# Attention stages of a three-layer block: stick units multiply pairs of keys, two-softmax units are normalised by two engines, rotary rows are written by two copies

**Trace summary.** The page is one execution under the profiler, slowest core; times in us unless marked ns, Lnnn a source line. Parts: engine busy times, 40 slices in busy tenths (PEclk is TensorE's granted clock), DMA queues, the critical chain, the costliest instruction groups (busy, mean ns, idle before and its releaser), DMA issues. The chain is left out here.

```text
span 2180.9 us, 34180 instructions
## 1 busy us (share of the span) xinstructions
PE 2094.5 (96%) x12670; PEld 1685.7 (77%) x12670; DVE 1203.5 (55%) x1934; ACT 858.4 (39%) x1347; POOL 976.4 (45%) x518
## 2 busy tenths in 40 slices
PE   8998899999999999999899999999998899999998
PEld 6667867788888888788668888888785578888887
DVE  5367437877427761461564777711596635777511
ACT  4454234333223332432664333323325643333332
POOL 5233013444534444386634444444565634444442
PEclk9999999999999999999999999999999999999999
DMA  5220012333332333243103333333331013333332
GB/s 153 61 60 22 9 52 78 88 100 100 106 87 88 96 97 101 76 135 97 40 1 97 87 96 96 90 101 97 99 94 52 11 39 89 96 96 96 93 95 91
DMA packets 344730, 177.91 MB, mean 82 GB/s; under 512 B 19756, under 2 KB 341671, under 8 KB 344495
## 3 DMA queue, kind: packets, MB, share of 16 engines
q1 hardware_dynamic: 343964, 174.22, 28.0%
q10 hardware_dynamic: 370, 2.20, 0.3%
q0 software_dynamic: 288, 0.03, 0.0%
HBM read 174.29 MB, written 2.13 MB: 81 GB/s over the span
## 5 line engine op out<-in xcount | busy, mean ns | idle before, releaser
L320 POOL TENSOR_TENSOR wlo<-raw,whi 128x1024 fp32r<-128x1024 f32 (+3 forms) x345 | 784.5, 2277 | 1046.7 <-ACT whi L1012 596.2
L333 PE MATMUL banks<-xhi,whi 128*128 128x512 f32 x1656 | 649.7, 392 | 2.5 <-DVE cb L1193 1.3
L335 PE MATMUL banks<-xhi,wlo 128*128 128x512 f32 x1656 | 645.2, 390 | 0.0
L334 PE MATMUL banks<-xlo,whi 128*128 128x512 f32 x1656 | 645.0, 389 | 0.0
L333 PEld LDWEIGHTS banks<-xhi,whi 128*128 128x128 f32 x1656 | 311.4, 188 | 71.0 <-issue 5.5
L335 PEld LDWEIGHTS banks<-xhi,wlo 128*128 128x128 f32 x1656 | 311.2, 188 | 65.4
L334 PEld LDWEIGHTS banks<-xlo,whi 128*128 128x128 f32 x1656 | 311.4, 188 | 64.0 <-issue 0.5
L1117 ACT ACTIVATE cb<-banks,conv 128x512 f32<-128x512 f32 x152 | 117.9, 778 | 440.1 <-DVE banks L1182 440.0
L1012 ACT ACTIVATE whi<-raw 128x1024 fp32r<-128x1024 f32 (+2 forms) x208 | 204.8, 989 | 178.2 <-DMA raw<-in_ffn_w_out_dram 74.9
L334 PE MATMUL banks<-glo,whi 128*128 128x512 f32 x608 | 236.5, 389 | 0.0
L333 PE MATMUL banks<-ghi,whi 128*128 128x512 f32 x608 | 236.5, 389 | 0.0
(11 more groups left out here) (477 smaller groups left out, 2499.5 us busy)
## 6 DMA issues: line engine op xcount, KB each, us to landing
raw<-in_ffn_w_in_dram SPq DMA_DIRECT2D x88, 512.0 KB, 3.9
raw<-in_w_ffn_up_dram SPq DMA_DIRECT2D x64, 512.0 KB, 4.1
raw<-in_w_ffn_down_dram SPq DMA_DIRECT2D x32, 512.0 KB, 3.8
raw<-in_ev_w_in_dram SPq DMA_DIRECT2D x25, 512.0 KB, 4.0
raw<-in_ffn_w_out_dram SPq DMA_DIRECT2D x32, 384.0 KB, 3.6
raw<-in_ffn_w_out_dram SPq DMA_DIRECT2D x32, 320.0 KB, 3.2
raw<-in_od_w_in_dram SPq DMA_DIRECT2D x19, 512.0 KB, 3.8
raw<-in_w_in_dram SPq DMA_DIRECT2D x16, 512.0 KB, 3.9
```

The lines of the kernel that those rows point to most:

```text
L320: return pool.tensor_tensor(wlo[c][:, 0:n, :], raw[b][:, 0:n, :], whi[c][:, 0:n, :].bitcast(F32), ALU.subtract)
L333: pe.matmul(acc, whi[b][:, k, :], hi(k), start=first and k == 0, stop=False)
L334: pe.matmul(acc, whi[b][:, k, :], lo(k), start=False, stop=False)
L335: mm = pe.matmul(acc, wlo[b][:, k, :], hi(k), start=False, stop=last and k == n - 1)
```

**Timings so far.**

| what | us |
|---|---|
| median of 3 runs (2181.12 to 2187.94) | 2183.58 |
| the profiled execution: its own time | 2182.67 |
| the profiled execution: span in the profile | 2180.9 |
| TensorE matmul busy | 2094.5 (96%) |
| VectorE busy | 1203.5 (55%) |
| GpSimd busy | 976.4 (45%) |
| ScalarE busy | 858.4 (39%) |
| granted TensorE clock, mean of the span | 0.993 |

**Task.**

```python
def stick_breaking_attention(q, k, v):          # per block of 128 queries
    z = jnp.einsum('bqhd,bkhd->bhqk', qb, k) * scale
    log1m = jnp.where(mask, jax.nn.log_sigmoid(-z), 0.0)
    after = lax.cumsum(log1m, axis=3, reverse=True) - log1m
    a = jnp.where(mask, jnp.exp(jax.nn.log_sigmoid(z) + after), 0.0)
    return jnp.einsum('bhqk,bkhd->bqhd', a, v)
    ...
# fox_attention and dsa_attention: p = softmax(s + bias); o = p @ v
# diff_attention:                  p = softmax(s1) - lam * softmax(s2); o = p @ v
```

**Modification.** A stick unit first multiplies neighbouring keys' sigmoid(-z) into pairs (`twice`, VectorE), and the running products go over `w/2` pairs. GpSimd multiplies the even keys' weights by their odd neighbour's sigmoid(-z) (`carried`), and then all weights by the running product of the later pairs, one instruction for each head. Of a unit of two softmaxes, GpSimd normalises the first head and VectorE the second. The rotary rows are written by two copies, each for all four tiles, at steps 9 and 10.

```diff
         def rotary(self, dve, u):
-            if not 0 <= u < 8:
+            if not 0 <= u < 2:
                 return
-            m, p0 = u // 2, u % 2 * HD
-            dve.wait_ge(self.taken.h, m + 1)
-            dve.tensor_copy(self.dk[p0:p0 + ROT, m, :], self.shared[KR_AT:KR_AT + ROT, :]).then_inc(self.keyed.h, 1)
+            p0 = u * HD
+            dve.wait_ge(self.taken.h, NT)
+            rows_ = self.shared[KR_AT:KR_AT + ROT, :].rearrange("p (o n) -> p o n", o=1).broadcast_to([ROT, NT, S])
+            dve.tensor_copy(self.dk[p0:p0 + ROT, :, :], rows_).then_inc(self.keyed.h, 1)
...
-            rest = [sb(ctx, f"rest{i}", [P, 2, S]) for i in range(2)] if sticks else None
+            rest = [sb(ctx, f"rest{i}", [P, 2, S // 2]) for i in range(2)] if sticks else None
+            twice = [sb(ctx, f"twice{i}", [P, 2, S // 2]) for i in range(2)] if sticks else None
...
                     if x.sticking:
+                        wait_ready(pool, u)
+                        carried.by(pool.tensor_tensor(e[:, :, 0:w:2], e[:, :, 0:w:2], sm[u % 2][:, :, 1:w:2], ALU.mult))
                         pool.wait_ge(scanned.h, sticks.index(u) + 1)
-                        normed.by(pool.tensor_tensor(e[:, :, 0:w - 1], e[:, :, 0:w - 1], rest[u % 2][:, :, 1:w], ALU.mult))
+                        pool.wait_ge(carried.h, sticks.index(u) + 1)
+                        for g in range(2):
+                            y = e[:, g, 0:w - 2].rearrange("p (j t) -> p j t", t=2)
+                            z = rest[u % 2][:, g, 1:w // 2].rearrange("p (j o) -> p j o", o=1).broadcast_to([P, w // 2 - 1, 2])
+                            ins = pool.tensor_tensor(y, y, z, ALU.mult)
+                        normed.by(ins)
...
                         pool.wait_ge(inved.h, softs.index(u) + 1)
-                        for g in range(2):
-                            ins = pool.tensor_scalar(e[:, g, 0:w], e[:, g, 0:w], mx[u % 4][:, 2, g:g + 1], None, ALU.mult)
-                        normed.by(ins)
+                        normed.by(pool.tensor_scalar(e[:, 0, 0:w], e[:, 0, 0:w], mx[u % 4][:, 2, 0:1], None, ALU.mult))
...
                         if early and not x.sticking:
-                            pe.wait_ge(early.keyed.h, 2 * (softs.index(i) // NT) + 2)
+                            pe.wait_ge(early.keyed.h, 2)
...
                     if early:
-                        early.rotary(dve, i - SUM)
+                        early.rotary(dve, i - SUM - NT)
...
+                            h = w // 2
+                            doubled.by(dve.tensor_tensor(twice[u % 2][:, :, 0:h], sm[u % 2][:, :, 0:w:2], sm[u % 2][:, :, 1:w:2], ALU.mult))
+                            dve.wait_ge(doubled.h, sticks.index(u) + 1)
                             for g in range(2):
-                                back = sm[u % 2][:, g, 0:w][:, ::-1]
-                                ins = dve.tensor_tensor_scan(rest[u % 2][:, g, 0:w][:, ::-1], back, back, 1.0, ALU.mult, ALU.min)
+                                back = twice[u % 2][:, g, 0:h][:, ::-1]
+                                ins = dve.tensor_tensor_scan(rest[u % 2][:, g, 0:h][:, ::-1], back, back, 1.0, ALU.mult, ALU.min)
                             scanned.by(ins)
                         else:
                             dve.wait_ge(exped.h, softs.index(u) + 1)
                             inved.by(dve.reciprocal(mx[u % 4][:, 2, :], mx[u % 4][:, 1, :]))
+                            if not x.paired:
+                                e = ex[u % 4][:, 1, 0:w]
+                                dve.wait_ge(inved.h, softs.index(u) + 1)
+                                second.by(dve.tensor_scalar(e, e, mx[u % 4][:, 2, 1:2], None, ALU.mult))
```

More of the change, by code:

```diff
@@ L1309, in attend @@
         SETS, TURN, COPY, SUM = 2, 3, 4, 5
-        scored, readied, stuck, barred, exped, inved, scanned, normed, halved, merged, flipped, ptaken, weighed, otaken = (
-            sig(n) for n in ("scored", "readied", "stuck", "barred", "exped", "inved", "scanned", "normed", "halved", "merged", "flipped", "ptaken",
+        scored, readied, second, stuck, carried, doubled, barred, exped, inved, scanned, normed, halved, merged, flipped, ptaken, weighed, otaken = (
+            sig(n) for n in ("scored", "readied", "second", "stuck", "carried", "doubled", "barred", "exped", "inved", "scanned", "normed", "halved", "merged", "flipped", "ptaken",
                              "weighed", "otaken"))
@@ L1316, in attend @@
         whole_ = [u for u in range(U) if not units[u].paired]
+        lone = [u for u in whole_ if not units[u].sticking]
         MORE = (8, 12) if pairs else (2, 14)
@@ L1347, in wait_weights @@
                 eng.wait_ge(normed.h, whole_.index(u) + 1)
+                if not units[u].sticking:
+                    eng.wait_ge(second.h, lone.index(u) + 1)
         with ExitStack() as ctx:
@@ L1451, in _ @@
                             if i >= 2 and units[i - 2].sticking:
-                                dve.wait_ge(scanned.h, sticks.index(i - 2) + 1)
+                                dve.wait_ge(carried.h, sticks.index(i - 2) + 1)
                             elif i >= 2:
@@ L1514, in _ @@
                             if n >= 2:
-                                act.wait_ge(scanned.h, n - 1)
+                                act.wait_ge(doubled.h, n - 1)
+                                act.wait_ge(carried.h, n - 1)
                             z = banks[:, b0:b0 + 2, 0:w]
```

**After the run.** The edit hardly moved the run time (+0.24%).

The changed kernel takes 2190.47 us (median of 13 runs, 2185.28 to 2194.41) against 2185.43 us (13 runs) of the kernel before on the same chip: a ratio of 1.0024, 95% interval 1.0016 to 1.0032, which is 3.5 to 7.0 us slower.

What follows compares the result with a forecast made beforehand. The prediction took VectorE's and GpSimd's summed instructions to bound the stick stage; 12 - 4 + 1, about +9 us, gave 2193 us, between 2178 and 2204.

Steps and rivals of the forecast that it cites:

- hinder each other: Stick units: VectorE reading two SBUF operands and GpSimd hold one resource in turn; a unit takes about 3.5 us.
- the stick units at +12 us: Stick units: the summed instructions of VectorE and GpSimd grow by about 12 us, almost all on the path.
- the odd layer's softmax units at -4: Odd layer's softmax units: halving GpSimd's work gains 4 us, as VectorE's new multiplication waits where GpSimd already runs.
- the even layer at +1: Even layer's attention: VectorE, busier at 32.5 of 43 us against GpSimd's 29.8, gets more work, +1 us.
- The largest chance, 0.62: Whole kernel: slower by over 0.3%, chance 0.62; within 0.3% had 0.25 and faster by over 0.3% had 0.13.
- The scans and pair products: Stick units, VectorE: scans fall from about 1.56 to 0.91 us a unit, -10 us; pair products about 0.5, +8 us.
- instead of 15: Stick units, GpSimd: three instructions of about 320 elements replace one of 640, 2.23 us instead of 1.31, +15 us.
- 6 at most before TensorE binds: Odd layer's softmax units: halving GpSimd's work can give at most about 6 us, then TensorE sets the time.
- The 1 us expected back from fewer rotary copies: Stick units, VectorE: writing the rotary rows with fewer copies gives perhaps 1 us back.

**Why the prediction was right in direction, and which term was too large.**

The main cause of the measured outcome is the pair products of the stick units: with them alone the kernel took 2190.48 us against 2184.90, ratio 1.0032 (1.0022 to 1.0043). They halve the length of VectorE's scans but add a strided multiplication on GpSimd and a pair product on VectorE. Leaving out only GpSimd's added multiplication shortened the stick units' stretch from 68.1 to 57.8 us, below the 59.1 us of the kernel before.

The prediction read from the old trace that VectorE and GpSimd hinder each other in the stick units, and that their common time would grow by about 12 us. The direction and the mechanism held. In the changed kernel VectorE shows 39.0 us for pair products and scans that need about 21.6 us undisturbed. When GpSimd's added multiplication was replaced by a fill of the same total time that reads no SBUF, the stretch fell from 68.1 to 63.2 us, and the pair products and scans inside such fills kept their undisturbed durations. The Trainium skill's page "SBUF — State Buffer", section "SBUF: two separate sides", describes this: GpSimd and VectorE share a pair of ports that one instruction locks for its whole length, and a VectorE instruction with two SBUF inputs contends only with a GpSimd instruction that reads SBUF. The trace and the fill agree, except that starts and ends of such instructions overlap (69 us of them in 68.1, below).

Term by term, the forecast put the stick units at +12 us, the odd layer's softmax units at -4 and the even layer at +1, +9 in all. The three stretches measured +9.0, -5.4 and +0.6. The largest chance, 0.62, went to a kernel slower by over 0.3%; the 0.24% measured (0.16 to 0.32%) fall within 0.3%, which had 0.25.

The step that was mis-sized is the stick units' +12 us, "almost all" of it on the path: the stretch grew by 9.0 us (7.3 with the stick part alone). Two errors in it partly cancel, so that 12 came as near to 9 as it did is in part luck. The first is a price. At the shortest duration seen for each width, the two engines' contending instructions come to about 54 us before (21.0 of multiplications, 24.6 of scans, 3.3 of copies, 4.7 of splits) and to about 69 us after (40.6, 21.6, 2.4 and 4.7). That is 16 us more and not 12. The scans and pair products came as priced; GpSimd's multiplications grew by about 20 us instead of 15, since the added one was taken at 0.75 us a unit, as for contiguous elements. It showed 18.6 us for 16 units, 1.16 us each with the time in which it is itself held up.

The second error is to count the whole sum as time. After the change 69 us of such instructions lie in a stretch of 68.1 us, in which both engines also wait for others, so their starts and ends overlap. Counted from the traces, the time in which at least one of them was under way is 51.9 us of 59.1 before and 61.2 us of 68.1 after. This grew by 9.3 us, as much as the stretch, and about 7 us of the stretch were free of them in both kernels. So the growth of that time did lie on the path, but the sum of durations was too large a measure of it.

Nor is exclusion all that the added multiplication costs: 5.4 of its 10.3 us stayed with the equally long fill, which excludes nobody. ScalarE's next sigmoids waited 8.5 us for that fill, and the granted clock was lower than without the multiplication, 0.86 against 0.94. What each of the two makes stays open.

The gain in the odd layer's softmax units was put at 4 us, with the fear that VectorE would wait for a GpSimd that already ran, and at 6 at most before TensorE binds; the row that this was read from (46 us, TensorE busy 38.0) leaves 8. The stretch shrank by 5.4 us in the whole change and by 3.6 with this part alone (2181.98 against 2184.90 us, ratio 0.9986, 0.9975 to 0.9997). VectorE in fact starts first here, as the changed kernel's timeline shows:

```profile
1750.23 0.16 DVE L1493 RECIPROCAL mx<-mx 128x2 f32<-128x2 f32 x1
1750.42 0.35 DVE L1497 TENSOR_SCALAR ex<-ex,mx 128x256 f32<-128x256 f32 x1
1750.48 1.08 POOL L1385 TENSOR_SCALAR ex<-ex,mx 128x256 f32<-128x256 f32 x1 [1.60 <-DVE mx L1493]
```

VectorE's multiplication of 256 keys takes 0.35 us and GpSimd's 1.08, where GpSimd alone had taken 0.92 for one. From 1735 us on VectorE's take 0.29, 0.35, 0.42 or 0.49 us by width, every time, so the loser is GpSimd, which has time left (20.2 us busy of 39.2, against 34.1 of 44.6). What is left there is TensorE, busy 35.7 of 39.2 us.

The even layer was put at +1 us because VectorE is the busier engine there. Its attention took 79.3 us with the whole change and 77.5 with the softmax part alone, against 78.7 before and 76.6 and 77.1 in two more kernels that left it unchanged: 1 us cannot be told from the 2.1 us between the unchanged ones. The 1 us expected back from fewer rotary copies did not show: 59.8 us of stick stretch with them alone.

The granted clock of the stick stretch fell from 0.97 to 0.87. Two neighbouring rows of the changed kernel (columns: length, TensorE's matmuls and weight loads, VectorE, ScalarE, GpSimd, clock, DMA) show how:

```profile
1711.00:1716.00 5.00, 2.23 (x22) 1.61 (x21) 4.97 (x8) 2.43 (x4) 4.27 (x4) 0.99 0.00 0
1716.00:1721.00 5.00, 4.55 (x22) 3.43 (x24) 2.75 (x7) 2.88 (x5) 4.52 (x6) 0.50 0.00 0
```

TensorE stood still for more than half of the first row; in the second the clock is at the lower of its two levels (0.50, 1.2 GHz) while TensorE is busy for 4.55 of 5 us. Over the stick stretch the same 348 matmuls kept it busy 50.8 us instead of 45.4. So the lower clock came after waits and is likely to have made the loss larger. It is not the whole cause, since at like clocks, 0.86 with the fill and 0.87 with the added multiplication, the stretch was 63.2 and 68.1 us. What share of the 9.0 us it has was not separated.

**What to carry to other kernels.**

Where two engines take turns at a shared resource, price a change by the sum of both engines' instructions on it, not by the engine that is relieved: halving VectorE's scans saved about 11 us of its time and added about 27 us of other work. Look for instructions whose duration in the trace is far above their minimum and which end when the other engine's ends. Added durations can overstate the loss: here they grew by 16 us, the time in which at least one of the two engines was at it by 9.3, and the stretch by 9.0. And test a change's parts alone: here one half was a gain of 0.14% under a loss of 0.32%.

**What the runs showed of the hardware.**

GpSimd's multiplication of every second float32 took 0.51 us at 128 elements, 0.85 at 256 and 1.17 at 384, about 2.6 ns an element, against 1.77 ns contiguous (0.63 us at 254, 1.99 at 1022). The Trainium skill's "GPSIMD Engine Reference", section "Performance pitfalls for Q7 kernels", has a price about half higher only for a read step of more than 8 bytes; here the step was 8 bytes, in reads and in the write, and the price was higher by 46%. Which of the accesses is to blame was not tried. Multiplying pairs by a broadcast factor cost nothing extra: 0.405 us at 126 elements, 1.09 us at 510. GpSimd's fill cost about 0.84 ns an element (0.305 us at 256, 0.952 at 1024). VectorE's copies of the rotary rows, with one SBUF operand, were held up as well: 0.42 us at their shortest before, 1.80 beside a GpSimd multiplication.
